# Two self-attentions of a four-layer block with scores laid out by key, the query's maximum as a contraction row, and row sums on VectorE

**Trace summary.** The page is one execution under the profiler, slowest core; times in us unless marked ns, Lnnn a source line. Parts: engine busy times, 40 slices in busy tenths (PEclk is TensorE's granted clock), DMA queues, the critical chain, the costliest instruction groups (busy, mean ns, idle before and its releaser), DMA issues. The chain is left out here.

```text
span 5570.0 us, 67310 instructions
## 1 busy us (share of the span) xinstructions
PE 4343.8 (78%) x26258; PEld 3342.2 (60%) x26258; DVE 2556.8 (46%) x4271; ACT 1596.0 (29%) x2988; POOL 787.3 (14%) x1010
## 2 busy tenths in 40 slices
PE   6599996996878799996678577627976976399994
PEld 1588885775764688885466477603555455266662
DVE  1355555996651376664421478646542231312212
ACT  0222221564221245553211233225432221111110
POOL 0000000111000130000100234223000200222321
PEclk9599998998988899998789788858997988599997
DMA  6222222223642100003422100010033025188895
GB/s 207 50 90 81 89 86 88 88 92 90 186 140 75 33 16 9 9 9 107 146 71 89 63 16 16 26 44 5 9 94 120 31 80 208 53 329 352 339 354 224
DMA packets 385651, 586.66 MB, mean 105 GB/s; under 512 B 101636, under 2 KB 276996, under 8 KB 359604
## 3 DMA queue, kind: packets, MB, share of 16 engines
q1 hardware_dynamic: 323192, 466.29, 24.9%
q0 software_dynamic: 55232, 116.01, 5.8%
q10 hardware_dynamic: 6912, 0.05, 0.1%
HBM read 586.57 MB, written 129.84 MB: 129 GB/s over the span
## 5 line engine op out<-in xcount | busy, mean ns | idle before, releaser
L1659 PE MATMUL mp_acc<-h0T,mp_w 128*128 128x512 f32 (+1 forms) x3456 | 663.6, 355 | 12.8 <-DVE mp_w L1715 12.8
L1659 PEld LDWEIGHTS mp_acc<-h0T,mp_w 128*128 128x128 f32 x3456 | 572.3, 190 | 104.1 <-DVE mp_w L1715 13.2
L1180 DVE TENSOR_REDUCE a_at_mx<-a_at_S 128x1 f32<-128x1280 f32 x128 | 190.9, 1492 | 192.2 <-PE a_at_S L1125 192.2
L320 PE MATMUL n_pt<-constants,n_xn 128*128 128x128 f32 x368 | 88.6, 424 | 195.4 <-DVE n_xn L307 195.4
L537 PE MATMUL m_out_acc<-m_out_w,m_out_a 128*128 128x512 f32 x864 | 203.0, 394 | 20.4 <-DVE m_out_a L599 20.4
L2501 PE MATMUL hg_O<-hg_v,hg_M 128*128 128x128 f32 x1024 | 151.6, 310 | 74.7 <-DVE hg_M L2441 74.4
L1722 DVE SCALAR_TENSOR_TENSOR mp_ca<-mp_u,m_cw,mp_ca 128x1284 f32<-128x1284 f32 x128 | 199.2, 1556 | 4.5
L320 PEld LDWEIGHTS n_pt<-constants,n_xn 128*128 128x128 f32 x368 | 72.0, 222 | 212.3 <-DVE n_xn L307 212.3
L2990 DVE SCALAR_TENSOR_TENSOR moe_sg<-moe_th,moe_gu 128x256 f32<-128x256 f32 x48 | 20.2, 421 | 389.4 <-ACT moe_th L2956 389.4
L1125 PE MATMUL a_at_S<-a_kT,a_qT 128*128 128x512 f32 (+1 forms) x768 | 179.8, 370 | 22.6 <-DVE a_at_pT L1167 3.1
L537 PEld LDWEIGHTS m_out_acc<-m_out_w,m_out_a 128*128 128x128 f32 x864 | 161.8, 189 | 58.1 <-DVE m_out_a L599 24.6
(11 more groups left out here) (552 smaller groups left out, 9270.0 us busy)
## 6 DMA issues: line engine op xcount, KB each, us to landing
mw_gate<-in_moe_w_gate_dram SPq DMA_DIRECT2D x32, 2048.0 KB, 15.1
mw_up<-in_moe_w_up_dram SPq DMA_DIRECT2D x32, 2048.0 KB, 20.1
mw_down<-in_moe_w_down_dram SPq DMA_DIRECT2D x32, 2048.0 KB, 12.3
mod_w<-in_mod_w_dram SPq DMA_DIRECT2D x12, 2048.0 KB, 8.0
mp_w<-in_m_in_w_dram SPq DMA_DIRECT2D x48, 512.0 KB, 4.1
scratch_cv<-mp_cv POOLq DMA_DIRECT2D x32, 640.0 KB, 3.2
scratch_sz<-mp_zo POOLq DMA_DIRECT2D x16, 640.0 KB, 3.7
ms_cx<-scratch_cv SPq DMA_DIRECT2D x8, 1280.0 KB, 6.1
```

The lines of the kernel that those rows point to most:

```text
L320: e = pe.transpose(pt[:, i % 2, k], xn[:, i % 2, k * P:(k + 1) * P], C["ident"])
L1180: v.tensor_reduce(mx[:, i:i + 1], S[i % 2][:, :, :].rearrange("p b n -> p (b n)")[:, 0:nkeys], AX.X, ALU.max).then_inc(mx_done, 1)
L1659: mm = pe.matmul(pp[:, i % BANKS, 0:b - a], w[:, c % 2, k], h[:, k, a:b], start=(t == 0 and k == 0), stop=(t == 2 and k == KD - 1))
```

**Old kernel.**

- median of 3 runs: 5577.92 us (5568.89 to 5586.09)
- the profiled execution: 5571.79 us
- its span: 5570.0 us
- busy share of the span: TensorE, its weight load, VectorE, ScalarE: 78%, 60%, 46%, 29%
- a_at: scores first seen at, last turned copies at: 2062.9, 2562.3 us
- m_at: scores first seen at, last turned copies at: 3847.5, 4116.9 us
- granted TensorE clock over the execution: 0.884 of full speed

**Reference program.**

```python
def attend(q, k, v):                      # grouped attention: 16 query heads, 4 key heads, width 64
    q = q.reshape(bsz, lq, A_NKV, A_REP, A_HEADDIM)        # 1024 queries, 1280 keys
    s = jnp.einsum('bqgrd,bkgd->bgrqk', q, k).astype(F32) * (A_HEADDIM ** -0.5)
    p = jax.nn.softmax(s, axis=-1).astype(v.dtype)
    o = jnp.einsum('bgrqk,bkgd->bqgrd', p, v)
    ...
    o_lat = (ol * jax.nn.silu(gl)) @ out_w

def one_block(qblk):                      # latent attention: 8 heads, query/key width 96, value width 64
    s = jnp.einsum('bqhd,bkhd->bhqk', qblk, k).astype(jnp.float32) * scale      # 1024 keys
    p = jax.nn.softmax(s, axis=-1).astype(v.dtype)
    return jnp.einsum('bhqk,bkhd->bqhd', p, v)
```

**Change tried.**

`attend_turned` takes the place of `attend_pairs` in both layers. Its unit is two heads and 512 queries. Ahead of each unit a first product of rounded operands, queries on the partitions, gives the maximum of each query (8 products of 128 queries a unit). The negated maxima are turned, copied and moved by two DMAs into one partition row of the query operand; the key operand has ones in that row. The full product then has the keys on its partitions, 128 at a time, and gives scores less the maximum; the exponential goes straight to SBUF and is the values' operand. The sums over keys are added up over the key tiles on VectorE, then over the partitions by a product with ones; their reciprocal is exp(-ln(sum)) on ScalarE, and VectorE scales the output before it is stored. `out_project_t` is called without `sums`. In a_at the lower half of the keys' second part is overwritten to hold the row of ones.

```diff
+def attend_turned(nc, name, C, pairs, nkeys, scale, approx, full, value, row_to, out_to, pre, pre_at, st_banks, prepare=None, bufs=None):
+    HQ = LAT // HALF
+    NT = HALF // P
+    units = [(p, c) for p in range(pairs) for c in range(HQ)]
+    U, nk, NI = len(units), nkeys // P, 2 * NT
+    banks = [(a, min(a + HALF, nkeys)) for a in range(0, nkeys, HALF)]
+    AT = [i * (nk - 4) // NI for i in range(NI)]
+    ROWS_AT = nk - 3
+    LAG, RP = 2, 4
+    n = U * nk
+    with Phase(nc, name) as f:
+        B = bufs(f) if bufs else None
+        PT = f.sb("PT", [P, RP, 2, HALF])
+        acc = f.sb("acc", [P, 2, 2, HALF])
+        mx, neg = f.sb("mx", [P, 2, NI]), f.sb("neg", [P, 2, NI])
+        mrow = f.sb("mrow", [NI, 2, P], row_to[1])
+        tot, oT, oo = f.sb("tot", [P, HALF]), f.sb("oT", [P, 2, HALF]), f.sb("oo", [P, 2, HALF])
+        M = f.ps("M", [P, len(banks), HALF])
+        ST = [f.ps(f"ST{i}", [P, HALF]) for i in range(st_banks)]
+        O, aux = f.ps("O", [P, HALF]), f.ps("aux", [P, HALF])
...
+        with nc.Block() as block:
+            @block.sync
+            def _(sp):
+                for u in range(U):
+                    sp.wait_ge(row_out, u + 1)
+                    if u >= 2:
+                        sp.wait_ge(st_mm, 2 * nk * (u - 1))
+                    for e in range(2):
+                        src = mrow[e * NT:(e + 1) * NT, u % 2]
+                        sp.dma_start(row_to[0](B, u, *units[u], e), src.bitcast(F32) if row_to[1] == F32R else src).then_inc(row_in[u % 2], 16)
+            @block.tensor
+            def _(pe):
+                def maximum(i):
+                    u, k = i // NI, i % NI
+                    if k == 0 and pre_at[0] > 1:
+                        pe.wait_ge(pre_done, u + 1)
+                    if i >= 1:
+                        pe.wait_ge(mx_done, i)
+                    qq, kk = approx(B, u, *units[u], k // NT, k % NT)
+                    for b, (a, z) in enumerate(banks):
+                        mm = pe.matmul(M[:, b, 0:z - a], qq, kk[:, a:z], start=True, stop=True)
+                    mm.then_inc(m_mm, 1)
+                def rows(u):
+                    pe.wait_ge(neg_done, u + 1)
+                    if u >= 2:
+                        pe.wait_ge(tot_done, u - 1)
+                    pe.transpose(aux[0:NI, 0:P], neg[:, u % 2], C["ident"]).then_inc(tr_mm, 1)
+                def scores(x):
+                    s, e = x // 2, x % 2
+                    u, kt = s // nk, s % nk
+                    if kt == 0 and e == 0:
+                        pe.wait_ge(row_in[u % 2], 32 * (u // 2 + 1))
+                        pe.wait_ge(pre_done, u + 1)
+                    if x >= st_banks:
+                        pe.wait_ge(e_done, x - st_banks + 1)
+                    terms = full(B, u, *units[u], e, kt)
+                    for t, (kk, qq) in enumerate(terms):
+                        mm = pe.matmul(ST[x % st_banks][:, :], kk, qq, start=(t == 0), stop=(t == len(terms) - 1))
+                    mm.then_inc(st_mm, 1)
+                def values(s):
+                    u, kt = s // nk, s % nk
+                    pe.wait_ge(e_done, 2 * s + 2)
+                    if kt == 0 and u >= 1:
+                        pe.wait_ge(o_taken, u)
+                    for e in range(2):
+                        mm = pe.matmul(O[e * 64:(e + 1) * 64, :], value(*units[u], e, kt), PT[:, s % RP, e], start=(kt == 0), stop=(kt == nk - 1))
+                    mm.then_inc(v_mm, 1)
+                def sums(u):
+                    pe.wait_ge(acc_done, (nk - 1) * (u + 1))
+                    if u + 2 <= U:
+                        pe.wait_ge(row_out, u + 2)
+                    for e in range(2):
+                        mm = pe.matmul(aux[e * 64:(e + 1) * 64, :], C["ones"][:, 0:64], acc[:, u % 2, e], start=True, stop=True)
+                    mm.then_inc(sum_mm, 1)
...
+                for s in range(n + LAG):
+                    u, kt = s // nk, s % nk
+                    if s < n:
+                        scores(2 * s)
+                        scores(2 * s + 1)
+                        if u + 1 < U:
+                            for k in range(NI):
+                                if AT[k] == kt:
+                                    maximum(NI * (u + 1) + k)
+                            if kt == ROWS_AT:
+                                rows(u + 1)
+                    if s >= LAG:
+                        values(s - LAG)
+                    if kt == 2 and 1 <= u <= U - 1:
+                        sums(u - 1)
+                sums(U - 1)
+            @block.scalar
+            def _(act):
+                def exponentials(s):
+                    for e in range(2):
+                        x = 2 * s + e
+                        act.wait_ge(st_mm, x + 1)
+                        if s >= RP and e == 0:
+                            act.wait_ge(v_mm, s - RP + 1)
+                            q = s - RP
+                            act.wait_ge(acc_done, (nk - 1) * (q // nk) + max(1, q % nk))
+                        act.activation(PT[:, s % RP, e], ST[x % st_banks][:, :], ACT.Exp, scale=scale).then_inc(e_done, 1)
+                def take_o(u):
+                    act.wait_ge(v_mm, nk * (u + 1))
+                    if u >= 2:
+                        act.wait_ge(final_done, u - 1)
+                    act.copy(oT[:, u % 2], O[:, :]).then_inc(o_taken, 1)
+                def take_sum(u):
+                    act.wait_ge(sum_mm, u + 1)
+                    if u >= 1:
+                        act.wait_ge(final_done, u)
+                    act.activation(tot[:, :], aux[:, :], ACT.Ln).then_inc(tot_done, 1)
+                    act.wait_ge(tot_done, u + 1)
+                    act.activation(tot[:, :], tot[:, :], ACT.Exp, scale=-1.0).then_inc(inv_done, 1)
...
+                for s in range(n):
+                    u, kt = s // nk, s % nk
+                    exponentials(s)
+                    if kt == 1 and u >= 1:
+                        take_o(u - 1)
+                    if kt == 2 and u >= 1:
+                        take_sum(u - 1)
+                    if kt == pre_at[1] and u + pre_at[0] < U:
+                        pre(act, B, u + pre_at[0], *units[u + pre_at[0]], pre_done, st_mm, m_mm, nk)
...
+            @block.vector
+            def _(v):
+                def largest(i):
+                    u, k = i // NI, i % NI
+                    v.wait_ge(m_mm, i + 1)
+                    v.tensor_reduce(mx[:, u % 2, k:k + 1], M[:, :, :].rearrange("p b n -> p (b n)")[:, 0:nkeys], AX.X, ALU.max).then_inc(mx_done, 1)
+                    if k == NI - 1:
+                        v.wait_ge(mx_done, i + 1)
+                        if u >= 2:
+                            v.wait_ge(tr_mm, u - 1)
+                        v.tensor_scalar(neg[:, u % 2], mx[:, u % 2], -1.0, None, ALU.mult).then_inc(neg_done, 1)
+                def row(u):
+                    v.wait_ge(tr_mm, u + 1)
+                    if u >= 2:
+                        v.wait_ge(row_in[u % 2], 32 * (u // 2))
+                    v.tensor_copy(mrow[:, u % 2], aux[0:NI, 0:P]).then_inc(row_out, 1)
+                def add(s):
+                    u, kt = s // nk, s % nk
+                    if kt == 0:
+                        return
+                    v.wait_ge(e_done, 2 * s + 2)
+                    done = (nk - 1) * u + kt - 1
+                    if kt == 1:
+                        if u >= 2:
+                            v.wait_ge(sum_mm, u - 1)
+                        v.tensor_tensor(acc[:, u % 2], PT[:, (s - 1) % RP], PT[:, s % RP], ALU.add).then_inc(acc_done, 1)
+                    else:
+                        v.wait_ge(acc_done, done)
+                        v.tensor_tensor(acc[:, u % 2], acc[:, u % 2], PT[:, s % RP], ALU.add).then_inc(acc_done, 1)
+                def final(u):
+                    v.wait_ge(inv_done, u + 1)
+                    v.wait_ge(o_taken, u + 1)
+                    if u >= 2:
+                        v.wait_ge(stored[u % 2], 16 * (u // 2))
+                    v.tensor_tensor(oo[:, u % 2], oT[:, u % 2], tot[:, :], ALU.mult).then_inc(final_done, 1)
...
+                for s in range(n):
+                    u, kt = s // nk, s % nk
+                    if s >= 1:
+                        add(s - 1)
+                    if u + 1 < U:
+                        for k in range(NI):
+                            if AT[k] == kt:
+                                largest(NI * (u + 1) + k)
+                        if kt == ROWS_AT:
+                            row(u + 1)
+                    if kt == 5 and u >= 1:
+                        final(u - 1)
...
...
...
-        heads = [([(qT[:, h], kT[:, h // 4, s]) for s in range(2)],
-                  (lambda g: lambda k: vv[:, k, g * 64:(g + 1) * 64])(h // 4),
-                  S["aoT"][h // 2 * P:(h // 2 + 1) * P, :]) for h in range(16)]
```

(90 more changed lines are left out.)

**Effect.** The kernel needs nearly the same time, 0.21% more.

The changed kernel takes 5584.39 us (median, 5581.41 to 5598.34) where the kernel before takes 5574.61 us in the same comparison (5566.13 to 5586.09). The ratio is 1.0021, with a 95% interval of 1.0014 to 1.0029: slower by about 0.2%. The profiled execution took 5587.22 us, its span 5585.4 us.

A forecast was written before the change was run, and what follows sets the result against it. The prediction took TensorE to bound both attentions before the change and VectorE after it. Savings of 40 us in a_at, 63 us in m_at and 8 us in the projections made 111 us, giving 5467 us, range 5400 to 5530.

The forecast's parts named there:

- TensorE bounds both attentions before the change: Both attentions before the change: TensorE busy 480.4 of 506 us and 250.4 of 275 us, at a clock of 0.99.
- VectorE would become the limit: Units of both attentions: VectorE's maxima, additions and scaling take 24 us in a_at, 19.3 us in m_at, more than TensorE's work.
- the forecast's own sums for TensorE: TensorE's scores, first products and values: 22 us at most per a_at unit, 7.8 + 4.5 + 4.4 us per m_at unit.
- The unit of the first attention: a_at, 16 units: 27.5 us each, with VectorE's 24 us, waits on the one buffer and the row's DMA.
- The unit of the second attention: m_at, 8 units: 23.5 us each with gaps, VectorE having 19.3 us and ScalarE 14 us.
- The waits: One buffer M: VectorE waits out a product where two maxima share a key tile; TensorE waits for each reduction; no separate size.
- The starts and the ends together: Operand rows, eight bare maxima, one row DMA and the last sum: 34 us in a_at; 30 us in m_at.
- The last units: The final unit of each attention, without maxima in a_at: 14 us there, 12 us in m_at.
- The output projections: Both projections lose the reciprocals' DMA, for which VectorE idled 28.2 us in one, mostly hidden: 8 us saved together.
- The strongest way to end slower: TensorE, less busy, loses full clock: 44 us a unit, a_at 700 us, kernel some 5700 us; slower given 0.06.

**Why the prediction was wrong.**

It forecast 5467 us (111 us less) and 10 us more were measured. The main cause of the outcome: TensorE was the limit of both attentions and stayed it, with its waits for the maxima in its own order. What the turns had cost it, the first product, the waits for the maxima and the sums took back, and each attention got a start of 32 us that nothing overlaps. With every first product issued twice the kernel took 5704.7 us, 120 us more, which is what the added product time comes to (118 us), while VectorE's work stayed the same; with six of eight first products of the first attention left out (the queries of four tiles sharing one tile's maxima) that attention took 402 us in place of 528, with TensorE busy in 377.1 of the 377.6 us past its start.

- That TensorE bounds both attentions before the change agrees with the record: it was busy 480 of 506 us and 250 of 275 us, and waited for other engines 6 and 23 us in all.
- That VectorE would become the limit, at 24 us a unit of the first attention and 19 us of the second, was wrong, and this is the step that failed. VectorE's own terms were right (maxima 1.49 us, additions 1.22 us). TensorE's were not: 22 and 17 us a unit were forecast, 27.4 and 29.1 us are measured without its waits. The forecast took every record of the trace for one product. The rounded products and the turns have one each, but the plain float32 products have two, so 16 records of values were 8 products and not 16, and four records of scores were two products and not four. Read rightly, the same rows give twice the price: values of 10.9 us a unit of the first attention where 5.5 was forecast (10.1 measured); in the second, scores of 15.7 us for 7.8 (14.6 measured, at 1.82 us for a key tile's two products, 3994.77 to 3996.59) and values of 8.7 us for 4.4 (8.1 measured). With that alone changed, the forecast's own sums for TensorE become 27.7 and 28.9 us a unit, above VectorE's 24 and 19 us. The Trainium skill, "FP8 and Floating Point Precision", section "TensorE Precision Notes", says that true float32 takes four passes through the array. The trace agrees: 0.91 us for a float32 product of 512 columns against 0.23 us for a rounded one.
- The unit of the first attention: 27.5 us forecast, 30.6 measured, 31.0 for the same work before. Turns of 9.4 us went (eight runs of 1.18 us). In came first products of 5.3 us, two waits of 1.58 us for a maximum, 1.0 us of sums by a product with ones, and 0.2 us for turning the maxima: 9.7 us. The sums and the turning of the maxima stand in no term of the forecast. The values became 1.6 us cheaper (11.7 to 10.1 us) and the scores some 0.5 us dearer. The unit of the second attention: 23.5 us forecast, 34.4 measured, 33.3 before; four waits of 1.32 us stand in it.
- The waits were foreseen, but added to VectorE's work and not to TensorE's. With the two first products of a key tile set apart in TensorE's order, and no work changed, the kernel took 5539.6 us, 45 us less than the changed kernel and 0.55% less than before. So the pairing is what made the change a loss rather than a small gain. Even so the two attentions ended only 3.4 and 1.1 us shorter than before, and the gain of that kernel is the projections'; with the attentions of before and the reciprocals left out the kernel took 5536.1 us. The pairing isn't all of the waiting: 21.6 us of 48.8 stay in the first attention, since a maximum that ends late holds the next product.
- The starts and the ends together were put at 34 and 30 us; the starts alone took 33.4 and 33.1 us, against 1.4 and 1.3 us before. In a start eight products and eight maxima alternate over one buffer, at a granted clock of 0.50. The last units, without maxima, were put at 14 and 12 us; at 2.13 us and 2.93 us for a key tile without a first product (2329.98 to 2332.11, 3991.84 to 3994.77) their ten and eight key tiles come to 21 and 23 us.
- The output projections: 8 us forecast, 36 us measured (32 and 4). In the kernel before, with the reciprocals neither loaded nor multiplied, the time fell by 40 us, to 0.9940, and the first projection from 168 to 135 us. The forecast took the 28 us for which VectorE waited on that load as mostly hidden; it was exposed: TensorE was busy 7 of the first 49 us of that stage, and 27.6 us with the reciprocals left out. It is the one stage in which the change gained, and the gain is had with the attention of before. That run leaves the whole division out, the eight multiplications of 1.22 us too, so it bounds what dropping the load may give; a version that divides elsewhere wasn't tried in the old layout.
- The strongest way to end slower was named as a lost clock, with the first attention at 700 us. It didn't come: the granted clock was 1.00 and 0.99 past the starts.

The sum of the parts: +18 us and +30 us in the attentions, -32 and -4 us in the projections, 12 of the 15 us by which the two spans differ. The other 4 us lie outside the stages touched, and what makes them isn't shown. Against the forecast (-40, -63 and -8 us) the attentions missed by 58 and 93 us and the projections by 28 us the other way. The length of the units makes up 47 of the 58 us (15 units of 3.1 us) and 76 of the 93 us (7 units of 10.9 us).

The row that shows two records for a plain float32 product is that of the first attention's values before the change, 2560 records for the 1280 products that the code issues:

```profile
L1144 PE MATMUL a_at_O<-a_at_pT,a_v 128*64 128x128 f32 x2560 | 167.6, 278 | 0.0
```

The start of an attention, in the changed kernel's timeline, VectorE and TensorE by turns:

```profile
2066.03 1.43 PE L1275 MATMUL a_at_M<-a_kT,a_qT 128*128 128x512 f32 x3 [5.86 <-DVE a_at_mx L1417]
2067.58 1.49 DVE L1381 TENSOR_REDUCE a_at_mx<-a_at_M 128x1 f32<-128x1280 f32 x1 [1.60 <-PE a_at_M L1275]
...
2069.12 1.44 PE L1275 MATMUL a_at_M<-a_kT,a_qT 128*128 128x512 f32 x3 [1.66 <-DVE a_at_mx L1381]
2070.59 1.49 DVE L1381 TENSOR_REDUCE a_at_mx<-a_at_M 128x1 f32<-128x1280 f32 x1 [1.53 <-PE a_at_M L1275]
```

One product and one maximum make 3.0 us, eight of them 24 us; ahead of them stand 5.9 us in which TensorE waits for the operand rows, behind them some 3 us for the row's turn and DMA.

**What to carry to other kernels.**

Before a price is taken from a row of the profile, divide its count by the number of products that the code issues there: a product may be more than one record, and an engine judged too cheap by half is ruled out as the limit. Where TensorE is the limit, a step taken from it (the turns) counts only less what takes its place on TensorE, the waits in its own order included; two products into one buffer that another engine must empty between them should have other products between them. A small load spread over many partitions at the start of a stage can hold back the stage's other work, and is tested by itself before a layout is rebuilt.

**What the runs showed of the hardware.**

Two float32 products with 64 output partitions each, issued for the lower and the upper half of PSUM's partitions, took 1.01 us together at 512 columns (four records), hardly more than one float32 product with 128 output partitions (0.91 us).

ScalarE's change from exponential to logarithm and back costs two table loads in each unit. Inside the attention they are off the path: TensorE waited 0.4 us in all for the exponentials; at its end, where only the last output is left, both stand between the last sum and the store (2578.30 to 2581.49 in the first attention, with the logarithm between them). The timeline of ScalarE in the changed kernel:

```profile
2319.54 0.60 ACT L1357 ACTIVATE a_at_tot<-a_at_aux 128x512 f32<-128x512 f32 x1 [0.53 <-PE a_at_aux L1311]
2320.15 1.28 ACT L1359 ACT_TABLE_LOAD   x1
2321.45 0.63 ACT L1359 ACTIVATE a_at_tot<-a_at_tot 128x512 f32<-128x512 f32 x1
```

The Trainium skill, "ScalarE: Activation LUTs", section "What ACT_TABLE_LOAD costs", gives 1283 ns for the load and about 1380 ns more for a drain. The load agrees, 1283 ns in every one of them. The drain isn't seen here: from the end of the logarithm (2320.14) to the start of the exponential (2321.45) are 1.31 us, and the measurement decides.

At a granted clock of 0.50, which is the 1.2 GHz level, a first product of a_at took 1.43 us of records; at 1.00, the 2.4 GHz level, the same product took 0.73 us. TensorE had been busy 11.9 of 27.6 us in the stretch at 0.50, in turns of about 1.4 us with waits of about 1.6 us between them.
